# First expert lookup and first twelve row gathers placed in the query stage of a product-key expert layer

## The diff under test

In the query stage VectorE ranks heads in pairs (0 and 1, then 2 and 3, then 4 and 5), and the lookup and softmax of the first four heads come after the last weight split, ahead of heads 4 and 5; ScalarE's exponentials move accordingly. GpSimd gets a part in the query block: as soon as the row numbers are there it issues the 8 gathers of u rows and the first 4 of v rows of group 0. For that, the buffers are laid out anew: the u rows of the even set lie in a new tile (which holds the keys before) and in `x`, the first v rows of the even set in `raw`. The gather stage skips what has been issued, and its rankings move one group ahead.

```diff
@@ -2609,7 +2609,22 @@
                                                            sem("peer_top_ready"), sem("peer_e_ready"),
                                                            sem("peer_eidx_ready"))
         x_put = sem("peer_x_put")
+        u_loaded = [[sem(f"u_loaded{s}_{b}") for b in range(GE)] for s in range(2)]
+        v_loaded = [[sem(f"v_loaded{s}_{b}") for b in range(GE)] for s in range(2)]
+        ur0 = sbuf(st, "u_rows_first", [P, GE // 2, D])
+        u_tab, v_tab = a["peer_u_2"][0], a["peer_v_2"][0]
         link = Steps(nc.vector, tstep)
+
+        def first_u_row(e):
+            return ur0[:, e, :] if e < GE // 2 else x[:, e - GE // 2, :]
+
+        def raw_row(e):
+            return raw[e // 2][:, 2 * (e % 2):2 * (e % 2) + 2, :].rearrange("p b n -> p (b n)")
+
+        def gather_row(to, table, t, k):
+            return nc.gpsimd.indirect_dma_start(
+                out=to, out_offset=None, in_=table,
+                in_offset=bass.IndirectOffsetOnAxis(ap=eidx[:, t, k:k + 1].bitcast(U32), axis=0))
 
         def top16(values, scratch, out_v, out_i):
 
@@ -2676,7 +2691,7 @@
         with ExitStack() as st2:
             qt = spare.rearrange("p (j t) s -> p j t s", j=2)
             kt_ = sbuf(st2, "peer_keys_t", [P, NQ, P])
-            keys = sbuf(st2, "peer_keys", [P, NQ, P])
+            keys = ur0[:, 0:NQ * P // D, :].rearrange("p j (q n) -> p (j q) n", n=P)
             k1_loaded, k2_loaded, kt_full, kt_read, s_full = (sem("keys1_loaded"), sem("keys2_loaded"),
                                                               sem("keys_t_full"), sem("keys_t_read"),
                                                               sem("peer_s_full"))
@@ -2723,16 +2738,28 @@
                 def _(dve):
                     for c in range(n):
                         split_second(low, c)
-                        if c >= 2:
-                            top_head(0, 2 * c - 3)
                         if c + 1 < n:
                             split_next(low, c)
+                        else:
+                            experts(0, 0)
+                            softmax(0, 0)
                         if c:
                             dve.wait_ge(sc_ready, 4 * (c - 1) + 1)
                             top_head(0, 2 * c - 2)
-                    experts(0, 0)
-                    softmax(0, 0)
+                            top_head(0, 2 * c - 1)
                     dve.wait_ge(sc_ready, 4 * n)
+
+                @block.gpsimd
+                def _(pool):
+                    pool.wait_ge(eidx_ready, 1)
+                    for e in range(GE):
+                        if e == GE // 2:
+                            pool.wait_ge(x_put, 16)
+                        gather_row(first_u_row(e), u_tab, 0, e).then_inc(u_loaded[0][e], 16)
+                    for e in range(GE // 2):
+                        if e % 2 == 0:
+                            pool.wait_ge(w_split[e // 2], state["g"] + n + 1)
+                        gather_row(raw_row(e), v_tab, 0, e).then_inc(v_loaded[0][e], 16)
 
                 @block.scalar
                 def _(act):
@@ -2745,6 +2772,8 @@
                                                pa[:, b, :].rearrange("p (f c) -> p f c", f=4)).then_inc(kt_read, 1)
                         if c + 1 < n:
                             split_next(high, c)
+                        else:
+                            exponentials(0, 0)
                         if c:
                             for t in range(TT):
                                 act.wait_ge(s_full, 4 * (c - 1) + t + 1)
@@ -2757,13 +2786,10 @@
                         act.wait_ge(s_full, 4 * (n - 1) + t + 1)
                         nc.scalar.copy(sc[:, t, 4 * n - 4:4 * n, :],
                                        pa[:, t, :].rearrange("p (f c) -> p f c", c=P)).then_inc(sc_ready, 1)
-                    exponentials(0, 0)
             stage_end(n)
         right.close()
         split_tiles.close()
 
-        u_loaded = [[sem(f"u_loaded{s}_{b}") for b in range(GE)] for s in range(2)]
-        v_loaded = [[sem(f"v_loaded{s}_{b}") for b in range(GE)] for s in range(2)]
         gelu_done, coef_ready, diag_ready, v_used, y_added = (
             sem("gelu_done"), sem("coef_ready"), sem("diag_ready"), sem("v_used"),
             sem("y_added"))
@@ -2772,22 +2798,22 @@
         out_stored = [sem(f"out_stored{t}") for t in range(TT)]
         PRE = 2 * GE
         with ExitStack() as st2:
-            ur = sbuf(st2, "u_rows", [P, 2, GE, D])
-            vr = sbuf(st2, "v_rows", [P, GE - 1, D])
+            ur1 = sbuf(st2, "u_rows", [P, GE, D])
+            vr = sbuf(st2, "v_rows", [P, 3 * GE // 2 - 1, D])
             xr = spare[:, 0:2, :].rearrange("p b n -> p (b n)")
             dots = sbuf(st2, "dots", [P, 2, GE])
             coef = sbuf(st2, "coef", [P, 2, GE])
             diag = spare[:, 2:6, :].rearrange("p j (e n) -> p j e n", e=4).rearrange("p (s j) e n -> p s (j e) n", s=2)
             trash = pb[:, :, :].rearrange("p (e b) n -> p e (b n)", e=2)
             hp = pa[:, 2:4, :].rearrange("p b n -> p (b n)")
-            u_tab, v_tab = a["peer_u_2"][0], a["peer_v_2"][0]
+
+            def u_row(s, e):
+                return ur1[:, e, :] if s else first_u_row(e)
 
             def v_row(s, e):
                 if s == 0:
-                    return vr[:, e, :] if e < GE - 1 else spare[:, 6:8, :].rearrange("p b n -> p (b n)")
-                if e < 4:
-                    return x[:, e, :]
-                return raw[e // 2 - 2][:, 2 * (e % 2):2 * (e % 2) + 2, :].rearrange("p b n -> p (b n)")
+                    return raw_row(e) if e < GE // 2 else vr[:, e - GE // 2, :]
+                return vr[:, GE // 2 + e, :] if e < GE - 1 else spare[:, 6:8, :].rearrange("p b n -> p (b n)")
 
             with nc.Block() as block:
                 @block.gpsimd
@@ -2798,13 +2824,11 @@
                         if table is u_tab and g % (NG // 2) == 0:
                             pool.wait_ge(eidx_ready, g // (NG // 2) + 1)
                         for e in range(GE):
+                            if g == 0 and (table is u_tab or e < GE // 2):
+                                continue
                             pool.wait_ge(used, g * GE + (e + 1))
-                            nc.gpsimd.indirect_dma_start(
-                                out=ur[:, s, e, :] if table is u_tab else v_row(s, e),
-                                out_offset=None, in_=table,
-                                in_offset=bass.IndirectOffsetOnAxis(
-                                    ap=eidx[:, t, first + e:first + e + 1].bitcast(U32), axis=0)
-                            ).then_inc(loaded[s][e], 16)
+                            gather_row(u_row(s, e) if table is u_tab else v_row(s, e), table, t, first + e
+                                       ).then_inc(loaded[s][e], 16)
 
                     for g in range(TT * NG):
                         gather(u_tab, g, g % 2, dot_done, u_loaded)
@@ -2819,7 +2843,7 @@
 
                             dve.wait_ge(dot_done, (t * NG + g) * GE + (PRE + e - 1))
                             nc.vector.tensor_tensor_reduce(
-                                out=trash[:, e % 2, :], in0=ur[:, g % 2, e, :], in1=hp,
+                                out=trash[:, e % 2, :], in0=u_row(g % 2, e), in1=hp,
                                 scale=1.0, scalar=0.0, op0=ALU.mult, op1=ALU.add,
                                 accum_out=dots[:, g % 2, e:e + 1]).then_inc(dot_done, 1)
 
@@ -2857,13 +2881,13 @@
                             if t and g == 0:
                                 add_rows(t - 1)
 
-                            if t == 0 and g < 3:
-                                top_head(0, 5 + g)
+                            if t == 0 and g < 2:
+                                top_head(0, 6 + g)
+                            elif t == 0 and g == 2:
+                                experts(0, 1)
                             elif t == 0 and g == 3:
-                                experts(0, 1)
-                            elif t == 0 and g == 4:
                                 softmax(0, 1)
-                            after = g - 5 if t == 0 else g - 2
+                            after = g - 4 if t == 0 else g - 2
                             if t + 1 < TT:
                                 if 0 <= after < 4:
                                     top_head(t + 1, after)
@@ -2887,8 +2911,8 @@
                             n_of = t * NG + g
                             act.wait_ge(dot_done, n_of * GE + (PRE + GE))
                             nc.scalar.activation(coef[:, g % 2, :], dots[:, g % 2, :], ACT.Gelu).then_inc(gelu_done, 1)
-                            after = g - 5 if t == 0 else g - 2
-                            if t == 0 and g == 3:
+                            after = g - 4 if t == 0 else g - 2
+                            if t == 0 and g == 2:
                                 exponentials(0, 1)
```

## The computation

```python
def peer_ffn(h, w_q, keys1, keys2, u_tab, v_tab):
    q = jnp.einsum('bsd,de->bse', h, w_q).astype(jnp.float32).reshape(B, S, PEER_HEADS, PEER_D_KEY)
    s1 = jnp.einsum('bshd,hnd->bshn', q[..., :PEER_HALF], keys1.astype(jnp.float32))
    s2 = jnp.einsum('bshd,hnd->bshn', q[..., PEER_HALF:], keys2.astype(jnp.float32))
    v1, i1 = lax.top_k(s1, PEER_TOPK)
    v2, i2 = lax.top_k(s2, PEER_TOPK)
    cand = (v1[..., :, None] + v2[..., None, :]).reshape(B, S, PEER_HEADS, PEER_TOPK * PEER_TOPK)
    vals, c = lax.top_k(cand, PEER_TOPK)
    e1 = jnp.take_along_axis(i1, c // PEER_TOPK, axis=-1)
    e2 = jnp.take_along_axis(i2, c % PEER_TOPK, axis=-1)
    expert = e1 * PEER_N_KEYS + e2
    gate = jax.nn.softmax(vals, axis=-1)
...
    def block(args):
        hb, eb, gb = args
        u = u_tab[eb]
        act = jax.nn.gelu(jnp.einsum('td,ted->te', hb, u), approximate=False)
        v = v_tab[eb]
        return jnp.einsum('te,ted->td', gb * act, v)
```

## Where the time went without the edit

| what | us |
|---|---|
| median of 3 runs (3352.87 to 3356.95) | 3356.65 |
| profiled execution, its own time | 3350.36 |
| its span | 3348.6 |
| PE busy | 2881.0 (86%) |
| DVE busy | 1839.0 (55%) |
| ACT busy | 898.6 (27%) |
| POOL busy | 1171.6 (35%) |
| first gather issued at | 2026.28 |

### One profiled run, no edit

One profiled execution on the slowest core, in us unless ns is written; L12 is line 12 of the kernel. 1 busy time (PEld: TensorE's weight loads), 2 busy tenths in 40 slices (PEclk: granted clock), 3 DMA queues, 4 the chain that ended last, 5 costly groups with the idle time before them and its releaser, 6 DMA issues. The chain is left out here.

```text
span 3348.6 us, 30995 instructions
## 1 busy us (share of the span) xinstructions
PE 2881.0 (86%) x10896; PEld 1904.8 (57%) x10896; DVE 1839.0 (55%) x3300; ACT 898.6 (27%) x1651; POOL 1171.6 (35%) x1212
## 2 busy tenths in 40 slices
PE   6999799999799889979999995777778777787877
PEld 5888487866477557779977782333333333333333
DVE  4761643243443446645534447788587668755553
ACT  2112222252344655531332331111111101111111
POOL 0000000000020013235100106777777777777773
PEclk7999997999899999989999998888888888898888
DMA  6452031310023002210132327999999999999997
GB/s 235 157 183 87 29 116 46 101 51 13 14 87 113 26 27 88 82 63 1 39 114 99 122 76 318 418 419 418 418 419 419 419 419 419 419 419 419 419 419 287
DMA packets 228771, 706.47 MB, mean 211 GB/s; under 512 B 23188, under 2 KB 25492, under 8 KB 227735
## 3 DMA queue, kind: packets, MB, share of 16 engines
q0 software_dynamic: 147456, 536.94, 39.3%
q1 hardware_dynamic: 81176, 167.76, 14.6%
HBM read 694.13 MB, written 10.49 MB: 210 GB/s over the span
## 5 line engine op out<-in xcount | busy, mean ns | idle before, releaser
L2821 DVE CUSTOM_DVE_ANT_0 proj_banks<-u_rows,work_banks 128x1024 f32<-128x1024 f32 x512 | 628.2, 1229 | 403.9 <-DMA u_rows<-in_peer_u_dram,eidx 374.3
L2907 PE MATMUL work_banks<-v_rows,sig 128*128 128x512 f32 x896 | 457.3, 674 | 178.5 <-ACT sig L2898 178.5
L2802 POOL DMA_INDIRECT u_rows<-in_peer_u_dram,eidx x512 | 485.0, 947 | 273.1 <-issue 134.3
L219 DVE TENSOR_TENSOR weights_low<-weights_raw,weights_high 128x2048 fp32r<-128x2048 f32 x108 | 251.3, 2327 | 455.8 <-ACT weights_high L214 445.3
L2907 PEld LDWEIGHTS work_banks<-v_rows,sig 128*128 128x128 f32 x896 | 192.3, 218 | 442.5 <-issue 369.7
L2907 PE MATMUL work_banks<-x_res,sig 128*128 128x512 f32 x512 | 281.3, 712 | 131.2 <-ACT sig L2898 126.9
L277 PE MATMUL proj_banks<-h_low,weights_high 128*128 128x512 f32 x896 | 358.3, 400 | 29.0 <-DVE weights_low L219 12.9
L214 ACT CAST weights_high<-weights_raw 128x2048 fp32r<-128x2048 f32 x108 | 206.0, 1907 | 616.0 <-PE proj_banks L277 599.2
L277 PE MATMUL proj_banks<-h_high,weights_high 128*128 128x512 f32 x896 | 353.1, 394 | 0.0
L277 PE MATMUL proj_banks<-h_high,weights_low 128*128 128x512 f32 x896 | 352.9, 394 | 0.0
L2907 PEld LDWEIGHTS work_banks<-x_res,sig 128*128 128x128 f32 x512 | 114.9, 231 | 297.4 <-ACT sig L2898 160.5
(11 more groups left out here) (473 smaller groups left out, 4510.7 us busy)
## 6 DMA issues: line engine op xcount, KB each, us to landing
weights_raw<-in_w_in_dram SPq DMA_DIRECT2D x36, 1024.0 KB, 5.1
weights_raw<-in_ret_w_in_dram SPq DMA_DIRECT2D x24, 1024.0 KB, 5.1
ret_gate<-in_mod_w_dram SPq DMA_DIRECT2D x20, 1024.0 KB, 8.4
weights_raw<-in_fox_w_in_dram SPq DMA_DIRECT2D x16, 1024.0 KB, 5.3
weights_raw<-in_ret_w_out_dram SPq DMA_DIRECT2D x8, 1024.0 KB, 5.1
weights_raw<-in_peer_w_q_dram SPq DMA_DIRECT2D x8, 1024.0 KB, 5.3
u_rows<-in_peer_u_dram,eidx POOLq DMA_INDIRECT x512, 16.3
ret_v<-in_mod_w_dram SPq DMA_DIRECT2D x4, 1024.0 KB, 13.9
```

Of the source, the lines that this page charges most:

```text
L219: nc.vector.tensor_tensor(wlo[h][:, :, :], raw[h][:, :, :], whi[h][:, :, :].bitcast(F32), ALU.subtract).then_inc(w_split[h], 1)
L2802: nc.gpsimd.indirect_dma_start(out=ur[:, s, e, :] if table is u_tab else v_row(s, e), out_offset=None, in_=table, in_offset=bass.IndirectO ...
L2821: nc.vector.tensor_tensor_reduce(out=trash[:, e % 2, :], in0=ur[:, g % 2, e, :], in1=hp, scale=1.0, scalar=0.0, op0=ALU.mult, op1=ALU.add, ...
L2907: last = nc.tensor.matmul(pa[:, half, :], diag[:, s, e, :], v_row(s, e)[:, half * CW:(half + 1) * CW], start=(first and e == 0), stop=(las ...
```

## Forecast, written ahead of the run

The prediction took TensorE as the limit until about 2022 us, then the DMA from the first gather on. Gathers 15.0 plus earlier stage close 2.3 gave 17.3 us: 3356.65 - 17.3 = 3339.4 us, range 3333 to 3346.

## On the chip

The edit hardly moved the run time (-0.46%).

| what | before, us | after, us |
|---|---|---|
| median | 3356.95 (5 runs) | 3337.77 (5 runs, 3334.35 to 3342.35) |
| ratio after / before, 95% interval | | 0.9954 [0.9934, 0.9974] |
| profiled execution, its own time | 3350.36 | 3341.51 |
| its span | 3348.6 | 3339.6 |

The ratio times 3356.95 gives 15.4 us saved, with 9 to 22 us as its interval; the medians lie 19.2 us apart.

A forecast was written before the change was run, and what follows sets the result against it.

The forecast's parts named there:

- twelve gathers are worth 15.0 us to the gather stage: Gather stage: twelve of 1024 gathers leave the bound stage at 1.247 us each, saving 15.0 us.
- the DMA alone sets this price: Gather stage: from the first gather on the DMA is the limit, 1.03 busy at 419 GB/s, 1.247 us a gather.
- nothing in the query stage is delayed: Query stage: paired rankings, 6.25 us a head, fit vector engine idle time; heads 4 and 5 finish before the last score copy.
- buffers come free in time, and nothing is paid back in the gather stage: Gather stage: one group's dots and one head's ranking take about 17.5 us against 20 us for 8 + 8 gathers.
- the term for the end of the query block: End of query stage: softmax moves ahead, so the stage closes at 2022.50 instead of 2024.80, saving 2.3 us.
- the tail after the last gather: After the gather stage's last gather: the time to the kernel's end was claimed unchanged.

## Review

### Why the forecast of the gain held, and which of its terms missed

**The cause.** The kernel became faster by 0.46% (ratio 0.9954, 95% interval 0.9934 to 0.9974) because twelve of the 1024 row gathers left a stage that the gathers bound, and were moved into the end of the query stage, where the DMA had moved 1 GB/s and GpSimd had nothing to do. With the reordered rankings, the early lookup and the new buffers kept and only the twelve gathers put back, the kernel took 3349.98 us, where the changed one took 3339.63 beside it and the kernel before 3355.61. So 10.4 of the 16.0 us between these medians are the early gathers' net (10.3 us by the traces, from the last score copy to the end); the rest is 5.6 us by the medians, with an interval from nothing to 9 us. The traces show 3.2 us of it, and 2.2 of these are the softmax that no longer stands between the last score copy and the first gather; no run takes the remainder apart.

**Right: twelve gathers are worth 15.0 us to the gather stage.** The forecast took 1.247 us each. From the first to the last gather of that stage, the trace shows 1279.35 us before and 1264.11 after, 15.24 us less, at an unchanged 419 GB/s; a second trace of the changed kernel shows 14.0 us less.

**Not shown: that the DMA alone sets this price.** The forecast called the DMA the limit of the stage and took 1.247 us as its pace. But that is the pace at which GpSimd issues, 0.94 us a gather and 0.30 between two, and it was the same when the twelve began on an idle DMA (most of their intervals are 1.24 to 1.25 us). The DMA is full as well (1.03 busy from 2350 to 3300 us) and falls slowly behind: a gather landed 6.5 us after its issue at the start of the stage before the change and 29.0 us after it at the end (medians). These 22.5 us are under 2% of the stage, so issue and DMA are limits of nearly the same height. The 15 us hold for both, as the twelve left both; no run separates them.

**Right: nothing in the query stage is delayed.** The forecast put two heads, of 6.25 us each, between two weight splits, and the indices 9.3 us after the last split. In the trace VectorE is done with each of the two pairs 0.32 us before the split behind it starts, TensorE works 20.00 of 20.00 us (1980 to 2000 us), and the indices come 9.3 us after the last split. The twelve gathers, issued while VectorE was ranking, took 14.03 us for eleven intervals, 1.28 us each, against 1.25 in the gather stage: hardly slower. The margin of the ranking is thin: a pair that took over 0.32 us longer would hold back a split.

**Right: buffers come free in time, and nothing is paid back in the gather stage.** GpSimd waited for no buffer in the stage; its pauses between two gathers stay at 0.30 us.

**Wrong: the term for the end of the query block.** The forecast said that with the softmax moved ahead "the stage closes with the score copy at 2022.50: 2.3 us more". That holds only if no gather is in flight: with the twelve gathers put back into the gather stage, the gap from the last score copy to the first gather of the next stage was 1.55 us, against 3.78 before, which is 2.2 us saved. With the twelve in flight it was 7.18 us: 3.4 us lost instead of 2.3 gained, 5.7 us off. The block doesn't end until the last early gather has landed: it is issued at 2024.77, lands 7.2 us later at about 2032.0, and the next block starts at 2032.7. This wait is about 5.1 us of the 5.7 (ScalarE stood 5.66 us instead of 0.57); the other 0.6 us stayed when the wait was taken out (a gap of 2.15 us instead of 1.55), and their cause is not shown. With GpSimd no longer emptying its transfers at the block's end, and nothing else changed, ScalarE's wait fell from 5.66 to 0.63 us and the part from the last copy to the end by 5.9 to 6.3 us (3330.16 us, ratio 0.9933 [0.9915, 0.9951]). With only eight gathers early, the last landed before the score copy ended and the gap was 1.58 us; that kernel took 3339.73 us. The last four of the twelve save 5.0 us at 1.247 us each (3.1 to 4.3 us from the first to the last gather in the traces) and cost 5.6 to 5.8 us of gap, so the change as made gains nothing that shows from them.

The trace of the kernel before could have told it: its first sixteen gathers of u rows landed 6.5 us after their issue (median), as the row below, of its DMA view from 1990 to 2060 us, shows. With row numbers at 2006 and eleven intervals of 1.247 us, the twelfth would be issued at about 2019.7 and land at about 2026.2, an estimate, 3.7 us after the score copy's end at 2022.50.

```profile
u_rows<-in_peer_u_dram,eidx POOLq DMA_INDIRECT x16, 6.5
```

The Trainium skill, Perfetto Trace Analysis, section "DMA Instruction — SWDGE (GPSIMD)", says that the profiler's end of such an instruction is where the descriptors are written, and not where the data have moved. This trace agrees: a gather shows as 0.94 us, and the twelve early ones landed 4.4 to 7.2 us after their issue. The forecast counted the twelve as done with their last issue, at about 2021 us, and had no term for the landing.

**Why the total came out near all the same: in part by luck.** The forecast was 3339.4 us; the measured ratio times the 3356.65 us that it started from gives 3341.2 us. By the traces, the part after the last score copy (which held the softmax before the change) became 13.5 us shorter (15.2 + 1.7 - 3.4), where 17.3 were forecast. So a term that was 5.7 us off was partly made good by a tail 1.7 us shorter (2.7 in the changed kernel's second trace), and the interval of the measured gain, 9 to 22 us, is too wide for the total to show the miss. The 1.7 us come from the tail after the last gather, which the forecast held unchanged. One part of it shows: gathers queue up, and between 3200 and 3306 us the median one landed 29.0 us after its issue before and 27.9 after. But this doesn't settle the tail: with eight gathers early the landing took 29.2 us and the tail was yet the shortest, 40.0 us against 43.0 before. In that kernel the granted clock of TensorE was 1.00, its upper level of 2.4 GHz, between 3310 and 3335 us, against 0.81 before and 0.86 after; the changed kernel's second trace had 0.84 and a tail of 40.3 us. How landing, clock and chance share those 1.7 to 3 us stays open.

**A limit of these numbers.** The profiled executions ended their last score copy anywhere from 2013.81 to 2028.72 us, 15 us apart. This spread arises before nearly all that the kernels differ in, and is as large as the gain; its cause stays open. It is why spans of single executions mislead here (9.0 us apart for a gain of 13.5) and why traces were cut at one event.

### What to carry to other kernels

If a stage is bound by transfers and the one before leaves the DMA and the issuing engine idle, each transfer issued early is worth its full pace in the bound stage. But count until it lands, not until it is issued: where the block's end waits for transfers in flight, an early one pays in full only if it lands before the other engines are done. Issue fewer, earlier, or keep the block's end from waiting, with every reader guarded by its own semaphore. And where the executions of a program differ by more than the effect, cut both traces at the same event.

### What the runs showed of the hardware

- The trace names a sequencer ("PEq") as the releaser after a block's end, whether the wait is 5.66 us for gathers in flight or 0.63 us without: this name doesn't tell what the block waited for. The landing time beside it does.
- The time from issue to landing of a gather grows through the stage. In the changed kernel it is 4.4 to 7.2 us for the twelve early ones, 14.5 in the middle (2500 to 2600 us), 27.9 at its end (3200 to 3306 us), while GpSimd shows no sign of being held. The source view of the changed kernel's gathers for that last stretch (idle time before them and how often, then landing), with 0.3 us before each, also after TensorE had freed a buffer:

```profile
  issue: 22.6, 74
  PE work_banks L2931: 1.8, 6
...
DMA to landing us min/median/max: 26.8/27.9/28.2
```
